# Feed-forward down projection as seven block products a chunk, on one core

### What does this kernel compute?

```python
f = jnp.square(jax.nn.relu(x @ w_up[l] + b_up[l])) @ w_down[l] + b_down[l]
x = layer_norm(DN_ALPHA * x + f, ln3_g[l], ln3_b[l])
```

### What does the change do?

The down product of a chunk (512 x 1024 hidden values times 1024 x 1024 weights) is done as a 2x2 block product with seven multiplications instead of eight: tokens, hidden features and output columns are each cut in half. The operands of the seven products are blocks of the hidden values (A), of the weights (B), and sums of them; the products are added to get the four blocks of the result. VectorE makes the weight sums T1 to T4 in place in the raw buffers (`tw`), and the sums and the low parts of the hidden blocks (`hb`, with ScalarE making the high parts); each product (`dp`, unit i, two token blocks t, 12 matmuls each) goes to a PSUM bank, and VectorE adds it to the totals. Products 2 and 4 are added onto the banks of products 0 and 1, after VectorE has taken those out. The low part of unit T2 is made by VectorE instead of GpSimd. A fourth raw buffer takes the place of part of the second pair of hidden buffers, and the down products of a chunk now follow its own up products at once. The residual is turned once, ahead of the first chunk (`rt`), and the last layer norm reads its input from SBUF totals instead of PSUM.

In `release`, `emit` appends a step to the common order in which each engine's program then plays its part; `unit_done` calls `release` when a unit's products have all been emitted.

```diff
+SUMS = (("B11", 0), ("T1", 0), ("B21", 3), ("T2", 0), ("B22", 1), ("T3", 2), ("T4", 3))
...
     def down(c):
-        if c == 3:
-            for r in (3072, 3584):
-                for o in (0, 512):
-                    full("down", 4, 512, lambda I, r=r, o=o: _slab(I["w_down"][0][r:r + 512], ar(o, o + 512)))
-            return
-        for m in range(4):
-            full("down", 8, 256,
-                 lambda I, r=1024 * c, o=256 * m: _slab(I["w_down"][0][r:r + 1024], ar(o, o + 256)))
-
-    up(0)
+        for r, o in ((0, 0), (512, 512), (0, 512), (512, 0)):
+            full("down", 4, 512, lambda I, r=1024 * c + r, o=o: _slab(I["w_down"][0][r:r + 512], ar(o, o + 512)))
+
     for c in range(4):
-        if c < 3:
-            up(c + 1)
+        up(c)
         down(c)
 
...
+        HB = [[sb(f"HB{i}{w}", [128, 4, 256], F32R, at=b_at + 8192 * i + 4096 * j if i < 4 else None) for j, w in enumerate("HL")]
+              for i in range(7)]
+        HA = sb("HA", [128, 4, T])
+        HX = sb("HX", [128, 2, T])
+        CT2 = sb("CT2", [128, 4, T])
+        raws.append(sb("raw3", [128, UNIT]))
...
-                low[u] = lo
+                low[u] = "d_lo" if sum_of[u] == "T2" else lo
                 held.append(u)
...
             while held:
-                emit("split", held.pop(0))
+                u = held.pop(0)
+                if sum_of[u] == "T1":
+                    emit("tw", u)
+                emit("split", u)
+                if sum_of[u] in ("B21", "B22", "T3"):
+                    emit("tw", u + 1)
 
...
+            if key == "up":
+                emit("hb", *meta)
...
-        def ff_down(c, n=4):
-            for u_ in range(n):
-                yield from project("down", 2, 8, (c, u_))
+        def ff_down(c):
+            for i in range(7):
+                u = at[0]
+                assert u == down_unit(c, i)
+                info[u] = ("down", 4, 2, "sum", (c, i))
+                for t in range(2):
+                    emit("dp", c, i, t)
+                    yield
+                unit_done(hold=c == 3 and i == 6)
 
         token_turn(2, half_in(("up", "up"), ((0, 0), (0, 1))), 8)
-        run(ff_up(0, 2))
-        for c in range(4):
-            if c < 3:
-                run(ff_up(c + 1))
-                run(ff_down(c))
-        run(project("down", 4, 4, (3, 0)), project("down", 4, 4, (3, 0)))
+        ups = ff_up(0, 2)
+        for n, j in ((4, 1), (2, 0)):
+            for _ in range(n):
+                next(ups)
+            emit("rt", j)
+        run(ups)
+        for c in range(3):
+            run(ff_down(c))
+            run(ff_up(c + 1))
 
 
...
+            def dp(c, i, t):
+                u = down_unit(c, i)
+                ts_ = slice(128 * t, 128 * t + 128)
+                if i in (2, 4):
+                    o_ = slot(*down_bank(c, i, t))
+                    e.wait_ge(*on("d_res", "dp", c, {2: 0, 4: 1}[i], t, i=1))
+                else:
+                    o_ = taken(e, *down_bank(c, i, t))
+                h, l = weights(u, 4)
+                high, low_ = HB[i]
+                high_no, low_no = ((1, 2), (2, 3), (1, 4), (3, 6), (4, 7), (2, 3), (5, 8))[i]
+
+                def ready(lo, k):
+                    step = ("hb", c, k // 2 if i in (0, 5) else 2 + k // 2)
+                    e.wait_ge(*(on("d_hid", *step, i=low_no) if lo else on("a_up", *step, i=high_no)))
+
+                e.wait_ge(*on("a_hi", "split", u))
+                for k in range(4):
+                    ready(0, k)
+                    mm(o_[:, :], high[:, k, ts_], h[:, k, :], k == 0 and i not in (2, 4), False)
+                for k in range(4):
+                    ready(1, k)
+                    mm(o_[:, :], low_[:, k, ts_], h[:, k, :], False, False)
+                for k in range(4):
+                    e.wait_ge(*on(low[u], "split", u, i=k + 1))
+                    m_ = mm(o_[:, :], high[:, k, ts_], l[:, k, :], False, k == 3)
+                m_.then_inc(S("p_pj"), 1)
+
+            def rt(j):
+                for i in range(4):
+                    o_ = taken(e, "rt", j, i)
+                    tb, c = 2 * j + i // 2, i % 2
+                    for q in range(4):
+                        e.wait_ge(*on("a_al", "al", 2, j, i=4 * c + q + 1))
+                        t = tr(o_[:, 128 * q:128 * q + 128], R[:, 4 * c + q, 128 * tb:128 * tb + 128])
+                    t.then_inc(S("p_tp"), 1)
 
...
-                    e.wait_ge(*on("a_up", "pj", u, m, j, part, i=1))
-                    if c > 1:
-                        e.wait_ge(*on("p_pj", *last_part(down_unit(c - 2, 3), 1, None)))
-                    else:
-                        e.wait_ge(*on("p_to", "to", 2, 3, 1))
-                    act(hidden(c)[0][:, k, :], buf[:, :], ACT.Square).then_inc(S("a_up"), 1)
...
+            def hb(c, u_):
+                ks = slice(2 * u_ % 4, 2 * u_ % 4 + 2)
+                first_half, second_half = slice(0, 256), slice(256, T)
+
+                def made(i):
+                    e.wait_ge(*on("d_hid", "hb", c, u_, i=i))
+
+                def high(i, a):
+                    act(HB[i][0][:, ks, :], a, ACT.Copy).then_inc(S("a_up"), 1)
+
+                if c:
+                    e.wait_ge(*on("p_pj", "dp", c - 1, 6, 1))
+                else:
+                    e.wait_ge(*on("p_to", "to", 2, 3, 1))
+                u = up_unit(c, u_)
+                e.wait_ge(*on("d_hid", *last_part(u, 1, 1 if info[u][3] == "in" else None)))
+                if u_ < 2:
+                    high(0, HA[:, ks, first_half])
+                    made(1)
+                    high(5, slot("s3", c, u_).rearrange("p (k n) -> p k n", k=2))
+                else:
+                    high(2, HX[:, :, first_half])
+                    made(1)
+                    high(1, HA[:, ks, second_half])
+                    made(2)
+                    high(3, HA[:, ks, first_half])
+                    made(5)
+                    high(4, HX[:, :, first_half])
+                    high(6, HX[:, :, second_half])
+
...
-                    tt(buf[:, :], buf[:, :], buf[:, :], ALU.mult).then_inc(S("d_hid"), 1)
-                    e.wait_ge(*on("d_hid", *step, i=1))
-                    tt(hidden(c)[1][:, k, :], buf[:, :], f32(hidden(c)[0][:, k, :]), ALU.subtract).then_inc(S("d_hid"), 1)
+                    tt(HA[:, k, :] if k < 4 else HX[:, k % 2, :], buf[:, :], buf[:, :], ALU.mult).then_inc(S("d_hid"), 1)
...
+            def hb(c, u_):
+                ks = slice(2 * u_ % 4, 2 * u_ % 4 + 2)
+                a1, a2 = HA[:, ks, 0:256], HA[:, ks, 256:T]
+                x1, x2 = HX[:, :, 0:256], HX[:, :, 256:T]
+                step = ("hb", c, u_)
+
+                def own(i):
+                    e.wait_ge(*on("d_hid", *step, i=i))
+
+                def low_part(i, a, no):
+                    e.wait_ge(*on("a_up", *step, i=no))
+                    tt(HB[i][1][:, ks, :], a, f32(HB[i][0][:, ks, :]), ALU.subtract).then_inc(S("d_hid"), 1)
+
+                u = up_unit(c, u_)
+                e.wait_ge(*on("d_hid", *last_part(u, 1, 1 if info[u][3] == "in" else None)))
+                if u_ < 2:
+                    s3 = taken(e, "s3", c, u_).rearrange("p (k n) -> p k n", k=2)
+                    tt(s3, a1, a2, ALU.subtract).then_inc(S("d_hid"), 1)
+                    low_part(0, a1, 1)
+                    own(1)
+                    low_part(5, s3, 2)
+                    return
+                tt(a2, a2, x2, ALU.add).then_inc(S("d_hid"), 1)
+                own(1)
+                tt(a1, a2, a1, ALU.subtract).then_inc(S("d_hid"), 1)
+                low_part(1, a2, 2)
+                low_part(2, x1, 1)
+                own(4)
+                tt(x1, x1, a1, ALU.subtract).then_inc(S("d_hid"), 1)
+                low_part(3, a1, 3)
+                own(5)
+                low_part(4, x1, 4)
+                low_part(6, x2, 5)
+
+            def tw(u):
+                b = u - ("B11", "T1", "B21", "T2", "B22", "T3", "T4").index(sum_of[u])
+                b11, b22, b12, b21 = (raws[home[source[b] + i]][:, :] for i in range(4))
+
+                def split_of(v):
+                    e.wait_ge(*on("a_hi", "split", v))
+                    e.wait_ge(*on(low[v], "split", v))
+
+                def operand(i):
+                    e.wait_ge(*loaded(source[b] + i))
+
+                def formed(v):
+                    e.wait_ge(*on("d_tw", "tw", v))
+
+                name = sum_of[u]
+                if name == "T1":
+                    split_of(b)
+                    operand(0)
+                    operand(2)
+                    t = tt(b11, b12, b11, ALU.subtract)
+                elif name == "T2":
+                    split_of(b + 1)
+                    operand(1)
+                    formed(b + 1)
+                    t = tt(b11, b22, b11, ALU.subtract)
+                elif name == "T3":
+                    formed(b + 1)
+                    t = tt(b12, b22, b12, ALU.subtract)
+                else:
```

(172 more changed lines are left out.)

105 lines of the change are left out of this document (55 added, 50 removed).

### What did one profiled run look like?

The page is one execution under the profiler, slowest core; times in us unless marked ns, Lnnn a source line. Parts: engine busy times, 40 slices in busy tenths (PEclk is TensorE's granted clock), DMA queues, the critical chain, the costliest instruction groups (busy, mean ns, idle before and its releaser), DMA issues.

```text
span 1720.5 us, 23473 instructions
## 1 busy us (share of the span) xinstructions
PE 1684.5 (98%) x9064; PEld 1362.2 (79%) x9064; DVE 861.5 (50%) x1769; ACT 766.8 (45%) x1311; POOL 747.2 (43%) x1001
## 2 busy tenths in 40 slices
PE   8999899999999999999999999999999999999998
PEld 7977567977988888887877777877788777787876
DVE  6498774534631212125656666166454554545445
ACT  6564752632642323224454445155445553534434
POOL 5554413422455555552455555555441333324430
PEclk9999999999999999999999999999999999999999
DMA  7422001211232232322212221211221311212201
GB/s 297 174 93 104 25 2 49 98 50 50 91 106 98 92 105 76 108 77 71 92 56 74 74 74 56 92 68 55 92 70 51 98 54 54 67 58 80 72 27 57
DMA packets 24807, 137.03 MB, mean 80 GB/s; under 512 B 2511, under 2 KB 5839, under 8 KB 11000
## 3 DMA queue, kind: packets, MB, share of 16 engines
q1 hardware_dynamic: 24696, 135.53, 23.2%
HBM read 133.40 MB, written 2.12 MB: 79 GB/s over the span
## 4 chain that ended last, share of the span: by engine, by line
PE 89%; DVE 5%; ACT 3%; DMA 1%; issue 1%; DVEq 0%; ACTq 0%; SPq 0%
PE ps L1451 86%; PE ps L1455 3%; DMA raw<-wall 1%; PE ps L1459 1%; ACT whi L1957 1%; DVE tmp L2402 0%; DVE XL L2477 0%; ACT XH L1957 0%; DVE XL L2473 0%; ACT L1957 0%; DVE ESG L2399 0%; DVE LG L2402 0%; DVE LNS L2433 0%; DVE mb L2405 0%; ACT tmp L1957 0%
## 5 line engine op out<-in xcount | busy, mean ns | idle before, releaser
L2911 POOL TENSOR_TENSOR wlo<-raw,whi 128x256 fp32r<-128x256 f32 (+1 forms) x916 | 671.3, 769 | 795.9 <-ACT whi L1957 795.8
L1957 ACT ACTIVATE whi<-raw 128x2048 fp32r<-128x2048 f32 (+4 forms) x135 | 231.5, 1718 | 193.8 <-PE ps L1451 185.1
L1451 PE MATMUL ps<-XH,whi 128*128 128x512 f32 (+1 forms) x1176 | 298.9, 375 | 4.0 <-ACT XH L1957 3.8
L1451 PE MATMUL ps<-XL,whi 128*128 128x512 f32 (+1 forms) x1176 | 281.8, 361 | 0.1
L1451 PE MATMUL ps<-XH,wlo 128*128 128x512 f32 (+1 forms) x1176 | 281.3, 361 | 0.0
L1451 PEld LDWEIGHTS ps<-XH,whi 128*128 128x128 f32 x1176 | 201.5, 190 | 43.3 <-ACT XH L1957 6.3
L1451 PEld LDWEIGHTS ps<-XL,whi 128*128 128x128 f32 x1176 | 205.3, 189 | 35.0 <-DVE XL L2477 0.3
L1451 PEld LDWEIGHTS ps<-XH,wlo 128*128 128x128 f32 x1176 | 205.4, 190 | 34.2
L2504 DVE TENSOR_TENSOR R<-ps,R 128x512 f32<-128x512 f32 (+1 forms) x112 | 73.0, 652 | 258.6 <-PE ps L1451 257.9
L1451 PE MATMUL ps<-BH,whi 128*128 128x512 f32 (+1 forms) x448 | 123.6, 395 | 0.0
L1451 PE MATMUL ps<-BL,whi 128*128 128x512 f32 (+1 forms) x448 | 118.3, 383 | 0.8 <-DVE BL L2838 0.8
(11 more groups left out here) (318 smaller groups left out, 2695.8 us busy)
## 6 DMA issues: line engine op xcount, KB each, us to landing
raw<-wall SPq DMA_DIRECT2D x107, 1024.0 KB, 4.8
raw<-wall SPq DMA_DIRECT2D x11, 512.0 KB, 3.5
raw<-wall SPq DMA_DIRECT2D x8, 576.0 KB, 3.6
raw<-wall SPq DMA_DIRECT2D x4, 768.0 KB, 4.1
BFL<-scr SPq DMA_DIRECT2D x2, 1024.0 KB, 7.0
outN<-Y SPq DMA_DIRECT2D x8, 256.0 KB, 2.1
MEM<-memT SPq DMA_DIRECT2D x2, 512.0 KB, 5.0
XTA<-x SPq DMA_DIRECT2D x2, 512.0 KB, 9.6
```

What stands on the lines that cost most here:

```text
L1451: return nc.tensor.matmul(o_, l, r_, start=start, stop=stop, skip_group_check=True)
L1957: return nc.scalar.activation(o_, i_, func, bias=bias, scale=scale)
L2911: t = tt(wlo[u % NSPL][:, c], raw[u % NRAW][:, c], f32(whi[u % NSPL][:, c]), ALU.subtract)
```

### What were the times without the change?

| | |
|---|---|
| timed runs, median (lowest to highest) | 1723.11 us (1722.65 to 1725.8) |
| the profiled execution, its own time | 1722.29 us |
| its span in the profile | 1720.5 us |
| TensorE (PE) busy | 1684.5 us, 98% |
| VectorE (DVE) busy | 861.5 us, 50% |
| ScalarE (ACT) busy | 766.8 us, 45% |
| GpSimd (POOL) busy | 747.2 us, 43% |
| chain that ended last | PE 89%, DVE 5%, ACT 3%, DMA 1%, issue 1% |

### What was expected?

TensorE was taken to bound the feed-forward stage: 1723 us, less 21.3 us of matmuls, plus 28 us of new waits, gave 1730 us. The forecast was 1729 us, slower, range 1710 to 1740 us.

### Faster or slower?

Change in run time: +1.3%.

The changed kernel takes 1745.78 us (median of 4 runs, 1745.28 to 1746.64) against 1723.96 us before; the ratio is 1.0126, 95% interval 1.0109 to 1.0144. It is slower by about 22 us, although TensorE has 96 matmuls less.

A forecast was written before the change was run, and what follows sets the result against it.

The forecast's parts named there:

- What the change saves: TensorE, down products: from 4 x 192 to 4 x 168 matmuls, 96 x 0.222 = 21.3 us off the path.
- The first step that failed: TensorE, feed-forward stage: 0.222 us per matmul, down products of the same form, everything else on TensorE unchanged.
- The idle time: TensorE in the four chunks: new waits of 7 us each, 4 x 7 = 28 us or a little less.
- VectorE's drain of the first product: Third product of each chunk: drain done 18 us after the up products, TensorE there at 10.7 us, 7 us idle.
- the sum T2: VectorE, ahead of the drain: four times as long as a block operation, about 4.3 us.
- GpSimd was to add 1 or 2 us: Low parts of weights: six units, nearer 7 us each beside VectorE, against 37.3 us of TensorE work; adds 1 or 2 us.
- squares and block operations: VectorE, ahead of T2 and the drain: 9 x 1.12 = 10 us.
- The slowing itself: VectorE beside GpSimd: a 128x512 subtraction between SBUF tiles takes 1.11 to 1.18 us, against 0.69 us alone.
- The rival of the prediction: VectorE's chain 12 to 13 us, waits 2 or 3 us per chunk, kernel near 1712 us; chance of faster 0.30.

### Why was the prediction right in direction and wrong in size?

The prediction was 1729 us, slower, with a range of 1710 to 1740 us; the kernel takes 1745.8 us. The direction is right, the time lies above the range.

**What the change saves.** The prediction took 96 matmuls of 0.222 us, 21.3 us, off the path. The count is right (9064 to 8968), but TensorE's busy time fell by 5.8 us only. The first step that failed is the one that priced all other matmuls at 0.222 us as before, with no term for the clock. In the second chunk TensorE was busy for 3.08 of 6.5 us after its first waits, and then had a granted clock of 0.50, 1.2 GHz, for the next 6.8 us; the other chunks show the same. These four stretches cost 11 of the 15.5 us of busy time that are missing, and one more behind the waits of the last norm cost 2.6 us. 1729 us and 15.5 us make 1744.5 us. No single wait in the chunks was longer than 1.8 us. With 18 extra matmuls a chunk in the gaps the clock stayed up in three of the four chunks, and 8.1 us of slow matmuls went (1738.7 us). By the Trainium skill, page "TensorE: Matmul & The Clock Gate", section "A second HAM failure mode: psum-queue depth-cycling", short idle times between groups of matmuls were frequent enough in one kernel to make the clock go back and forth; the trace agrees, with the 0.50 above.

**The idle time.** The prediction put it at 28 us; the span has 29.4 us more. But 28 us were to be in the four chunks, and there the trace shows 23.9 us (17.7 for GpSimd, 5.8 for drains, 0.4 for a hidden block); some 5 us come from the last norm, which the prediction left out. That 28 us lie so near is luck: the prediction gave all of them to the drain, which holds TensorE for 5.8 us, and none to GpSimd, which holds it for 17.7 us. The right direction rests on the same luck.

**Which wait ends last.** This is the other step that failed. The prediction named VectorE's drain of the first product, behind the squares, the hidden blocks and the sum T2: 18 us after the up products, where TensorE arrives at 10.7 us. GpSimd was to add 1 or 2 us, and not even these are in its sum of 28 us. Its own figures say more, six units of 7 us against 37.3 us of TensorE work, and they set GpSimd's total against a whole chunk, not each low part against the product that reads it. In the second chunk the drain ended 13.8 us after the up products. The squares began 1.0 us after them, not 3 us, since T1's high part was done by then; squares and block operations took the forecast 10.0 us (they are ten, which the prediction counted as nine, and the last two ran at 0.68 us while GpSimd stood idle); and the sum T2 took 2.28 us, not 4.3 us. TensorE, which had already waited 1.2 us for T1's low part, came to the drain at 12.5 us. The drain is worth 1.3 us of waiting a chunk (1.8 us in the first), GpSimd's low parts 4.7 us (3.5 us in the first). With T2's sum put behind the drains alone, the drain's wait in the second chunk vanished and GpSimd's grew by the same 1.3 us: 1746.3 us, no gain.

**The main cause.** GpSimd delivers the low parts of two of the seven weight blocks, T1 and B21, too late for the second and third product. With these two low parts cut to 4 of every 256 columns, and all else in place, the kernel took 1711.5 us, 34 us less than the changed one and 11.5 us less than before: of the waits for GpSimd only 2.5 us in the last chunk stayed, and in the first three chunks the slow clock went with them. This also relieved VectorE, whose instructions beside GpSimd became shorter, but the drain behind them isn't the cause: with its own wait taken away, as told above, nothing was gained. The two low parts are late for three reasons that act together. A product is 24 matmuls, 5.3 us (before, a unit was 48 matmuls), while a low part of 2048 columns takes GpSimd 8 x 0.73 = 5.8 us alone and 8.76 us beside VectorE. It starts late, because every unit goes through VectorE's sum (for a T block), ScalarE's high part and then GpSimd, each in the fixed order of its engine and behind the hidden blocks; GpSimd stood idle for 11.3 us ahead of T1. And VectorE has its densest stretch at the same time: with five of the eight hidden-block operations of two up units cut to almost nothing in three chunks, 10 us came back, 1735.4 us, and 3.3 us of waits for GpSimd stayed in each of the three. Moving T1 forward gave 6 us (1739.6 us); moving T1, B21 and the drain forward made both low parts punctual in the second chunk, but GpSimd then idled 8.6 us ahead of B22, and the kernel took 1743.2 us. The shares of the three reasons stay open: no run took the mutual slowing away while leaving both engines' work whole.

**The slowing itself** was forecast and holds: a 128x512 subtraction by VectorE takes 0.68 us with GpSimd still and 1.1 to 1.2 us beside it. The prediction had it grow with the length of the instruction, to 4.3 us for a weight sum. It didn't: T2's sum, which began while GpSimd stood idle, took 2.28 us, and T3's, begun beside it, 2.80 us. Where VectorE made T2's low part, its instruction took 1.21 us, and 0.68 us once GpSimd's two low parts were cut. By the Trainium skill, page "SBUF — State Buffer", section "Who interferes with whom", a VectorE instruction with two SBUF inputs and a GpSimd instruction that reads SBUF contend, and the later one waits for the whole of the earlier; the trace agrees for GpSimd's 128x256 instruction of 0.73 us: one that began 0.8 us into VectorE's 2.28 us weight sum lasted 2.06 us, one that began 0.6 us into the 2.80 us sum lasted 2.78 us, and both ended about 0.6 us after the sum beside them.

**The rival of the prediction** was a chain of VectorE of 12 to 13 us, if it and GpSimd hardly overlap, with 2 or 3 us of waiting a chunk and about 1712 us. Its chain nearly came true, 13.8 us with 1.3 us of waiting for the drain, though the two engines did overlap. The kernel still wasn't faster, because this way too had no price for GpSimd's lateness and the half clock. The run with GpSimd's two low parts cut, where both are nearly gone, took 1711.5 us.

### What carries over to other kernels?

When fewer matmuls per unit of weights make TensorE faster, price every engine that prepares operands per product, not per stage: here GpSimd was busy for 47% of the span and still too late, because a product (5.3 us) became shorter than the low part of its weights (5.8 to 8.8 us). Look for the step that an idle engine waits for ahead of its burst; here, moving steps forward in a chain over three in-order engines moved most of the wait to the next block and gained 6 us at best. And count short waits twice: matmuls behind a cluster of them ran at half clock for a while, here 15.5 us beside 29.4 us of idle time.

### What did the runs show of the hardware that was not expected?

The granted clock of TensorE fell to 0.50 though no single wait was longer than 1.8 us; TensorE had been busy for 3.08 of the 6.5 us before. With 72 extra matmuls in these gaps, 16 us of work, the second to fourth chunk kept a granted clock of 1.00 and the kernel became 7 us faster (1738.7 us). GpSimd's instruction of 128x256 took 2.06 us when a 2.28 us instruction of VectorE ran beside it and 2.78 us beside one of 2.80 us, against 0.73 us alone.
